# Both heads' transposes ahead of the values, and the squares of an attention stage moved from GpSimd to ScalarE and VectorE

**Profile.** How to read it: one execution, slowest core, us unless ns; L and a number is a source line. 1 busy time by engine, 2 the same in 40 slices (tenths; PEclk the granted TensorE clock), 3 DMA queues, 4 the chain that set the end, 5 groups by cost and what they waited for, 6 DMA issues and landing times.

```text
span 2521.9 us, 35357 instructions
## 1 busy us (share of the span) xinstructions
PE 2431.9 (96%) x14576; PEld 1960.7 (78%) x14576; DVE 703.6 (28%) x1841; ACT 390.0 (15%) x856; POOL 495.0 (20%) x1008
## 2 busy tenths in 40 slices
PE   7989999999898999999999999999999999999997
PEld 4455556544455799999999999999987878787885
DVE  3021077222356212222222222222222222222223
ACT  3010067121232100000000001010110001000002
POOL 4888851310011000000000001100100000000001
PEclk9999999999998999999999999999999999999999
DMA  8261110600012654466666677778899888888886
GB/s 234 83 103 41 67 35 2 219 34 34 1 76 113 273 177 184 161 227 228 227 227 228 236 261 252 266 273 292 300 316 352 319 331 326 322 321 318 322 314 261
DMA packets 241985, 526.76 MB, mean 209 GB/s; under 512 B 32013, under 2 KB 45581, under 8 KB 241820
## 3 DMA queue, kind: packets, MB, share of 16 engines
q1 hardware_dynamic: 227760, 482.45, 52.0%
q0 software_dynamic: 13968, 41.85, 7.4%
q10 hardware_dynamic: 92, 0.15, 0.0%
HBM read 489.91 MB, written 48.24 MB: 213 GB/s over the span
## 4 chain that ended last, share of the span: by engine, by line
PE 90%; DVE 3%; POOL 3%; ACT 2%; issue 1%; DMA 1%; SPq 0%; POOLq 0%; ACTq 0%; DVEq 0%
PE ps L1948 42%; PE ps L1979 12%; PE ps L1196 11%; PE ps L1958 8%; PE ps L610 7%; PE ps L894 1%; PE ps L1928 1%; PE ps L906 1%; PE ps L1936 1%; PE ps L882 1%; PE ps L599 1%; ACT px L1625 1%; PE ps L1210 1%; DMA U<-u_dram 1%; PE ps L1203 0%
## 5 line engine op out<-in xcount | busy, mean ns | idle before, releaser
L1948 PE MATMUL ps<-xT,wch 128*128 128x128 f32 (+16 forms) x8192 | 1082.7, 294 | 1.0 <-ACT xT L2113 1.0
L1948 PEld LDWEIGHTS ps<-xT,wch 128*128 128x128 f32 x8192 | 1067.0, 191 | 15.6 <-issue 7.2
L2033 DVE TENSOR_SCALAR glu<-ps,b1s 128x128 f32<-128x128 f32 (+16 forms) x256 | 96.3, 376 | 828.4 <-PE ps L1948 823.7
L1979 PE MATMUL ps<-act,wch 128*128 128x256 f32 (+15 forms) x2048 | 308.7, 313 | 0.0
L1979 PEld LDWEIGHTS ps<-act,wch 128*128 128x128 f32 x2048 | 303.2, 190 | 3.6
L2144 ACT ACTIVATE sg<-glu 128x256 f32<-128x256 f32 (+16 forms) x128 | 58.5, 457 | 1293.2 <-DVE glu L2033 1272.0
L1871 POOL COPY b1s<-b1T 128x16 f32 x32 | 6.2, 194 | 1036.8 <-DVE outT L2051 703.8
L1958 PE MATMUL ps<-wch,act 128*128 128x512 f32 x480 | 208.5, 592 | 0.0
L1958 PEld LDWEIGHTS ps<-wch,act 128*128 128x128 f32 x480 | 90.1, 190 | 107.6 <-issue 107.6
L610 PE MATMUL ps<-xnT,wa 128*128 128x512 f32 x384 | 165.9, 592 | 0.9 <-ACT xnT L473 0.9
L1880 POOL DMA_INDIRECT acc_dram<-orow,idx_s x47 | 74.8, 1591 | 455.6 <-ACT orow L2128 239.7
(11 more groups left out here) (336 smaller groups left out, 2036.2 us busy)
## 6 DMA issues: line engine op xcount, KB each, us to landing
wch<-in_w SPq DMA_DIRECT2D x128, 2048.0 KB, 12.1
wch<-in_w SPq DMA_DIRECT2D x128, 1024.0 KB, 8.5
wa<-in_w_in SPq DMA_DIRECT2D x4, 2048.0 KB, 10.4
b2bc<-in_b SPq DMA_DIRECT2D x16, 512.0 KB
acc_dram<-h SPq DMA_DIRECT2D x10, 512.0 KB, 3.1
skew_dram<-line_dram SPq DMA_DIRECT2D x8, 576.0 KB, 11.5
xrow<-in_x SPq DMA_DIRECT2D x8, 512.0 KB, 5.8
wa<-in_w_xkv SPq DMA_DIRECT2D x2, 2048.0 KB, 8.6
```

Source lines behind the costliest of these rows:

```text
L1948: last = nc.tensor.matmul(m.ps[:, 2 + g % 3, part * WIN:part * WIN + W], m.wch[2 * h + part][:, k, cols], m.xT[i % 2][:, k, 0:W], start=(k ...
L1979: last = nc.tensor.matmul(m.ps[:, 5 + j % 3, 0:W], m.wch[4 + k // 2][:, k % 2, j * P:(j + 1) * P], m.act[i % 2][:, k, 0:W], start=(k == 0) ...
L2033: v.tensor_scalar(m.glu[:, b, n, 0:W], bank[:, 0:W], m.b1s[:, i % 2, j:j + 1], LIMIT, ALU.add, ALU.min).then_inc(glu_ok, 1)
```

**Starting point.**

- time, median of 3: 2524.64 us (2523.59 to 2524.99)
- profiled execution, its time: 2523.59 us
- its span: 2521.9 us
- TensorE busy in the span: 2431.9 us (96%)
- VectorE, ScalarE, GpSimd busy: 703.6, 390.0, 495.0 us
- chain that ended last: TensorE 90%, VectorE 3%, GpSimd 3%, ScalarE 2%
- mean granted TensorE clock: 0.989 of full speed

**Reference program.**

```python
xn = _rmsnorm(h, norm_mix[l])
proj = xn @ w_in[l]                       # q, k, v (8 heads of 64) and u
...
y_a = _dilated_attention(q, k, v, rel_bias).reshape(Bsz, S, D_A)
y_b = _s5_mixer(u, ...)
mix = jnp.concatenate([_rmsnorm(y_a, g_out_attn[l]), _rmsnorm(y_b, g_out_ssm[l])], axis=-1)
h = h + mix @ w_out[l]
h = h + _memory_attention(_rmsnorm(h, norm_xattn[l]), _rmsnorm(mem, norm_mem[l]), ...)
h = h + _moe(_rmsnorm(h, norm_moe[l]), ...)     # 32 experts, 4 for each token
```

**Patch.** TensorE now transposes both heads of a step and then takes the values of the step before; until now these values stood between the two heads. The squares of a pair move from GpSimd to ScalarE (`squares`), and the sums into `sqacc` move to VectorE, into `finish`. `finish` and `squares` come three steps earlier than `finish` did: at steps 11, 19 and 27 and after the last step. GpSimd has nothing left to do in this stage.

```diff
--- before.py
+++ after.py
@@ -883,17 +883,18 @@
                                             m.kT[rows, hp, 512 * n:512 * n + w], start=True, stop=True)
                 last.then_inc(scored, 1)
 
-        def transposes(i, h):
+        def transposes(i):
             q = steps[i][1]
-            pe.wait_ge(scaled, 2 * i + h + 1)
-            for n in range(halves[i]):
-                g = prob_units[i] + halves[i] * h + n
-                if g >= 2:
-                    pe.wait_ge(probs_copied, g - 1)
-                for kb in range(4 * n, min(4 * n + 4, q + 1)):
-                    last = nc.tensor.transpose(m.ps[:, 4 + g % 2, (kb % 4) * P:(kb % 4 + 1) * P],
-                                               m.sc[2 * (i % 3) + h][:, kb * P:(kb + 1) * P], m.ident[:])
-                last.then_inc(probs_t, 1)
+            for h in range(2):
+                pe.wait_ge(scaled, 2 * i + h + 1)
+                for n in range(halves[i]):
+                    g = prob_units[i] + halves[i] * h + n
+                    if g >= 2:
+                        pe.wait_ge(probs_copied, g - 1)
+                    for kb in range(4 * n, min(4 * n + 4, q + 1)):
+                        last = nc.tensor.transpose(m.ps[:, 4 + g % 2, (kb % 4) * P:(kb % 4 + 1) * P],
+                                                   m.sc[2 * (i % 3) + h][:, kb * P:(kb + 1) * P], m.ident[:])
+                    last.then_inc(probs_t, 1)
 
         def values(i):
             hp, q = steps[i]
@@ -918,11 +919,9 @@
             if i + 2 < N:
                 scores(i + 2)
             if i < N:
-                transposes(i, 0)
+                transposes(i)
             if i:
                 values(i - 1)
-            if i < N:
-                transposes(i, 1)
 
     def vector(dve):
         v = nc.vector
@@ -961,6 +960,11 @@
             v.tensor_copy(m.yaT[:, hp, q * P:(q + 1) * P], m.ps[:, 6 + i % 2, 0:P]).then_inc(raised, 1)
 
         def finish(hp):
+            for half in range(2):
+                cols = slice(512 * half, 512 * half + 512)
+                if hp:
+                    dve.wait_ge(squared, 2 * hp + half + 1)
+                    v.tensor_tensor(m.sqacc[:, cols], m.sqacc[:, cols], m.sqa[:], ALU.add).then_inc(summed, 1)
             dve.wait_ge(squared, 2 * hp + 2)
             dve.wait_ge(raised, NB * (hp + 1))
             v.tensor_scalar(m.yaT[:, hp, :], m.yaT[:, hp, :], m.g_oa[:, hp:hp + 1], None, ALU.mult).then_inc(finished, 1)
@@ -972,8 +976,8 @@
                 normalise(i - 1)
             if i >= 3:
                 raise_rows(i - 3)
-            if i >= 7 and (i - 7) % NB == NB - 1:
-                finish((i - 7) // NB)
+            if i >= 4 and (i - 4) % NB == NB - 1:
+                finish((i - 4) // NB)
         finish(PAIRS - 1)
 
     def scalar(act):
@@ -1000,26 +1004,22 @@
                         act.wait_ge(valued, step_of[g - PT] + 1)
                     nc.scalar.activation(m.prT[:, g % PT, 0:width(q, n)], m.ps[:, 4 + g % 2, 0:width(q, n)], ACT.Copy).then_inc(probs_copied, 1)
 
+        def squares(hp):
+            act.wait_ge(raised, NB * (hp + 1))
+            for half in range(2):
+                cols = slice(512 * half, 512 * half + 512)
+                if hp >= 1 and 2 * hp + half >= 3:
+                    act.wait_ge(summed, 2 * hp + half - 2)
+                nc.scalar.activation(m.sqa[:] if hp else m.sqacc[:, cols], m.yaT[:, hp, cols], ACT.Square).then_inc(squared, 1)
+
         for i in range(N + 1):
             if i < N:
                 exps(i)
             if i:
                 copies(i - 1)
-
-    def gpsimd(pool):
-        for hp in range(PAIRS):
-            pool.wait_ge(raised, NB * (hp + 1))
-            for half in range(2):
-                cols = slice(512 * half, 512 * half + 512)
-                row = m.yaT[:, hp, cols]
-                if hp == 0:
-                    nc.gpsimd.tensor_tensor(m.sqacc[:, cols], row, row, ALU.mult).then_inc(squared, 1)
-                else:
-                    if 2 * hp + half >= 3:
-                        pool.wait_ge(summed, 2 * hp + half - 2)
-                    nc.gpsimd.tensor_tensor(m.sqa[:], row, row, ALU.mult).then_inc(squared, 1)
-                    pool.wait_ge(squared, 2 * hp + half + 1)
-                    nc.gpsimd.tensor_tensor(m.sqacc[:, cols], m.sqacc[:, cols], m.sqa[:], ALU.add).then_inc(summed, 1)
+            if i >= 4 and (i - 4) % NB == NB - 1:
+                squares((i - 4) // NB)
+        squares(PAIRS - 1)
 
     def attended(eng):
         eng.wait_ge(valued, N)
@@ -1048,8 +1048,7 @@
         eng.wait_ge(gain_in, 16 * 14)
 
     done = AfterC(attended, squares_read, scanned, scores_free, turned_free, values_free, scaled_rows, gains)
-    return Programs(sync, tensor, vector, scalar, gpsimd), done
-
+    return Programs(sync, tensor, vector, scalar, None), done
 
 def phase_de(nc, m, a, sem, c_done):
 
@@ -2491,7 +2490,6 @@
     @block.gpsimd
     def _(pool):
         first.gpsimd(pool)
-        second.gpsimd(pool)
         third.gpsimd(pool)
         fourth.gpsimd(pool)
         fifth.gpsimd(pool)
```

**After the run.** Run time went up by 0.94%.

| | before | after |
|---|---|---|
| time, median | 2524.81 us (2523.59 to 2525.40) | 2548.39 us (2547.75 to 2549.34) |
| ratio, 95% interval | | 1.0094 (1.0078 to 1.0110) |
| span of the profiled execution | 2521.9 us | 2545.5 us |
| attention stage, first scores to the first product behind it | 317.7 to 442.9: 125.2 us | 316.8 to 461.5: 144.7 us |

The kernel became slower by 23.6 us, where +11 was predicted. The lengths of a stage are differences of landmarks read to 0.1 us. In the traces 19.5 us of it lie in the attention stage.

The account below looks back on a forecast made before the run. TensorE was taken to set the pace, busy 116.3 of the attention stage's 124 us. The terms 14.6 - 1.5 - 3 + 4 - 3 gave +11.1 us, so 2536 us, 8 in 10 between 2528 and 2543.

Parts of the forecast that it names:

- TensorE sets the pace of the attention stage: Attention stage: TensorE is busy 116.3 of 124 us, VectorE 92.7, ScalarE 90.3; the stage's gain or loss reaches the end.
- +14.6 us: New finish right ahead of the maxima: they start 4.0 us late for pair 0, 5.3 for pairs 1 and 2.
- less 1.5 for the old places: Attention stage: the three old finishes inside it go away, -1.5 us.
- 5.3 us were forecast as their delay: Maxima behind finish, pairs 1 and 2: 1.9 us, two squares and adds in lockstep (0.63 + 0.68 each), then gain 0.8.
- VectorE had no lead: At the new finish: VectorE has no lead, as the next transpose already waited 0.43 us for it.
- -3 us for GpSimd's work: Scaling on VectorE: GpSimd's squares and sums slowed it and TensorE waited for part; without them -3 us.
- +4 us for waits for a free bank: Transposes of both heads, two banks: the third unit waits for the first copy, about 0.25 us in 16 steps, +4.
- -3 given back: Attention stage: copies done earlier and a last step without a wait give back some 3 us.
- The net of +1: New order of the transposes: +4 us for bank waits against some 3 us given back.
- The strongest rival: Attention stage: new order shortens the chain behind TensorE's 7.7 us idle, queued work hides lockstep; near 2518 us; faster 0.07.

**Why the prediction was wrong in size and right in direction.**

The prediction said slower, by 11.1 us; the kernel became slower by 23.6 us (2524.81 to 2548.39), more than twice as much and above the range of 2528 to 2543.

**Main cause.** VectorE, which takes the row maxima that TensorE's next scores need, stops in the middle of its queue for squares that ScalarE makes only behind the copies of the same step. It does so at three places inside the stage, for 5.05, 5.23 and 5.22 us, and for the second and third pair its sums take turns with the squares. TensorE stalls behind it for 3.41, 4.88 and 4.88 us, and then runs at half clock for a while. With the same squares and sums on the same engines, but two buffers and the sums and gain three steps behind the squares, the kernel took 2527.71 us: 20.7 of the 23.6 us were gone.

**TensorE sets the pace of the attention stage, and what it loses there reaches the end.** Right. Its waits for the maxima rose from 2.2 to 14.7 us, and the stage from 125.2 to 144.7 us.

**VectorE's sums and gain come earlier, stand right ahead of the next maxima and wait for the squares: +14.6 us, less 1.5 for the old places.** Right in mechanism, and the sum is near: the three stalls of TensorE are 3.41, 4.88 and 4.88 us, 13.2 in all. The durations were sound too: a square took 0.63 us, a sum 0.69, the gain 0.75. Part of the agreement is luck. At the second pair the next maxima began 7.2 us behind VectorE's last copy of rows, where 5.3 us were forecast as their delay, because VectorE came to the wait earlier and ScalarE's copies ahead of the squares had first stood 2.00 us for TensorE's transposes. Against that, the forecast took it that VectorE had no lead, so that TensorE would lose the whole delay; in the changed trace TensorE still had queued work for 3.7 us after VectorE had stopped.

**The step that failed: nothing in the sum for TensorE's clock.** Around each of the three stalls the granted clock fell to half (1.2 instead of 2.4 GHz), and the matmuls ran at it for 3.4, 4.6 and 4.8 us; behind the second and the third the first four instructions of scores took 1.65 us instead of 0.92. With matmuls in the stalls whose results nobody reads the clock stayed full, the stage took 4.5 us less by the trace, and the median fell by 9.0 us to 2539.37, which lies inside the forecast range. The Trainium skill, TensorE: Matmul & The Clock Gate, section "Part 1: The HAM clock gate", says that a gate passes half or all of the clock's pulses by how busy the array has been of late. The trace agrees: 0.50 behind a wait of 4.88 us, 1.00 behind the same wait when it was filled. The forecast read 1.00 throughout the stage of the kernel before and took it as given, though its own stalls of 4 to 5 us were longer than any wait of that stage. With the clock kept full the loss is 14.6 us, 3.5 above the forecast, and the -3 us for GpSimd's work, judged next, is of that size.

**GpSimd's work goes away, so VectorE's scaling gets faster and TensorE waits less for it: -3 us.** Wrong. The scaling did get faster: without GpSimd the scaling of two times 896 columns took 1.28 us where it took 2.79 beside it, and the gain took 1.55 us beside GpSimd's work instead of 0.75. The Trainium skill, SBUF — State Buffer, section "SBUF: two separate sides", has GpSimd and a VectorE instruction that runs in a two-port mode take turns at a shared pair of ports, each for its whole instruction. That fits these two pairs of durations, but no run here tested it by itself. The faster scaling bought nothing that can be seen. Behind the first steps TensorE waited only 1.7 us for VectorE's scaling and maxima in the kernel before, so 3 us were not there to win; and with the new order of the transposes alone, GpSimd still at its squares, these waits were gone. In the changed kernel VectorE only reached its wait for ScalarE earlier, and without the wait the stage took 126.1 us with the squares off GpSimd and 125.0 us with them on it.

**Transposes of both heads together, +4 us for waits for a free bank and -3 given back.** The net of +1 was right within the noise: alone, this order took 2524.76 us, ratio 1.0001 (0.9991 to 1.0010). TensorE waited 8.1 us in 16 steps for a bank to be copied, 5.6 more than before, and the stage was no longer.

**What is left.** Of the 19.5 us in the stage, 12.5 are TensorE's longer wait for the maxima and 4.5 the clock. About 1 of the other 2.5 goes with the added squares and sums, by the stages of 126.1 us with this work and no wait and 125.0 us with the new order alone; the rest is not split further. Behind the stage the changed trace is 5.0 us longer and ahead of it 0.9 shorter. There the cross-attention took 51.7 us before and 53.2 after, but 49.6 to 53.2 in kernels that differ in the attention stage alone, and the stretch from the start of its last products (those that read `oT`) to the first products of the experts 170.0 us before, 172.6 after and 172.4 in the kernel with the new order alone, which is as fast as the kernel before. So these parts vary with no cause that the change gives, and whether any of the 5.0 us belongs to it stays open.

**The strongest rival, that the kernel would become faster.** It said that the new order would shorten the chain of transposes, copies and exponentials and that queued work would hide the wait. The new order alone left the stage at 125.0 us against 125.2, and at the place that the change uses the queued work hid only part of the wait. With squares and gain three steps later TensorE did have work queued: VectorE waited 3.2 to 3.4 us each time, the first stall was 1.19 us, and the kernel took 2535.75 us.

**What to carry to other kernels.**

Before work moves to an idle-looking engine, look at what stands ahead of it in that engine's queue at that step, and put the consumer far enough behind that nobody waits; that VectorE and ScalarE were both busy for only three quarters of the stage did not help when one of them waited for the other in the queue that feeds TensorE. Two buffers instead of one and the consumer three steps later together turned +23.6 us into +3; with the squares as well as the consumer three steps later, and one buffer, about +11.5 was left. Ask also what the other engine will itself be waiting for: a square of 0.63 us cost VectorE a wait of 4.5 us, because copies stood ahead of them and transposes of TensorE ahead of the copies. Price a stall of TensorE by its length and by the matmuls behind it: here those behind stalls of 3.4 to 4.9 us ran at half the clock.

**What the hardware showed that was not expected.**

- Three stalls of 3.4 to 4.9 us each went with 3.4 to 4.8 us of matmuls at a granted clock of 0.50, in a stage that ran at 1.00 before. The drop came while TensorE was idle at the two longer ones, and 0.6 us after it had begun again at the one of 3.41 us. It did not come when matmuls filled the stalls.
- With squares and gain three steps later, the clock stayed at 1.00 around a stall of 1.19 us and went to 0.50 at stalls of 2.66 and 4.4 us.
- 8.1 us of waits of TensorE for a copied bank, in 16 pieces of up to 0.7 us, left the length of the stage as it was (125.0 against 125.2 us) and the clock at 1.00.
- The gain of one pair (128 x 1024, fp32) on VectorE took 0.75 us with GpSimd idle and 1.55 us while GpSimd was adding squares.
